# The sink as a 257th score column, and a masking operation that writes the exponential's bias

**Profile.** One profiled execution on the slowest core, in us unless ns is written; L12 is line 12 of the kernel. 1 busy time (PEld: TensorE's weight loads), 2 busy tenths in 40 slices (PEclk: granted clock), 3 DMA queues, 4 the chain that ended last, 5 costly groups with the idle time before them and its releaser, 6 DMA issues. The chain is left out here.

```text
span 2364.7 us, 34822 instructions
## 1 busy us (share of the span) xinstructions
PE 2160.7 (91%) x12285; PEld 1643.1 (69%) x12286; DVE 1576.7 (67%) x1799; ACT 1256.6 (53%) x1477; POOL 542.5 (23%) x522
## 2 busy tenths in 40 slices
PE   5978999797899974999999999999999999999993
PEld 4745888574588833777777777777777777777762
DVE  4487334558733354788767687768788987888872
ACT  3257223425722213677655565556667765667753
POOL 1040000034000032233322232323232332333321
PEclk8989999997999966999999999999999999999996
DMA  7210332621033225999887898889999998999965
GB/s 235 84 32 1 94 108 71 214 81 32 1 96 110 95 98 192 354 373 368 305 281 268 295 317 291 274 296 321 319 345 367 369 327 305 316 325 342 366 226 173
DMA packets 224996, 536.03 MB, mean 227 GB/s; under 512 B 27289, under 2 KB 104378, under 8 KB 224874
## 3 DMA queue, kind: packets, MB, share of 16 engines
q1 hardware_dynamic: 199722, 482.42, 57.1%
q0 software_dynamic: 24784, 52.25, 8.7%
q10 hardware_dynamic: 432, 0.59, 0.1%
HBM read 496.29 MB, written 38.92 MB: 226 GB/s over the span
## 5 line engine op out<-in xcount | busy, mean ns | idle before, releaser
L1294 DVE TENSOR_TENSOR w_lo_e<-raw_e,w_hi_e 128x2048 fp32r<-128x2048 f32 x384 | 872.8, 2290 | 250.3 <-ACT w_hi_e L1163 250.3
L1163 ACT ACTIVATE w_hi_e<-raw_e 128x2048 fp32r<-128x2048 f32 x384 | 727.6, 1911 | 101.4 <-PE banks L1414 98.1
L1409 PE MATMUL banks<-w_hi_e,x_hi 128*128 128x512 f32 x1024 | 335.2, 409 | 21.2 <-issue 18.9
L1409 PE MATMUL banks<-w_hi_e,x_lo 128*128 128x512 f32 x1024 | 322.6, 396 | 0.0
L1414 PE MATMUL banks<-w_lo_e,x_hi 128*128 128x512 f32 x1024 | 280.5, 396 | 0.8 <-DVE w_lo_e L1294 0.8
L448 DVE TENSOR_TENSOR w_lo_m<-raw_m,w_hi_m 128x2048 fp32r<-128x2048 f32 (+2 forms) x56 | 118.2, 2110 | 207.6 <-ACT w_hi_m L443 207.2
L1409 PEld LDWEIGHTS banks<-w_hi_e,x_hi 128*128 128x128 f32 x1024 | 183.4, 190 | 72.9 <-issue 31.1
L1414 PEld LDWEIGHTS banks<-w_lo_e,x_hi 128*128 128x128 f32 x1024 | 192.9, 189 | 47.4 <-DVE w_lo_e L1294 3.0
L1409 PEld LDWEIGHTS banks<-w_hi_e,x_lo 128*128 128x128 f32 x1024 | 194.1, 190 | 45.4
L585 PE MATMUL banks<-h_hi,w_hi_m 128*128 128x512 f32 x496 | 203.6, 410 | 17.3 <-DMA bias_rows<-in_pool_scale 13.2
L587 PE MATMUL banks<-h_hi,w_lo_m 128*128 128x512 f32 x496 | 194.5, 392 | 0.0
(11 more groups left out here) (264 smaller groups left out, 3203.6 us busy)
## 6 DMA issues: line engine op xcount, KB each, us to landing
raw_e<-in_w_up SPq DMA_DIRECT2D x256, 1024.0 KB, 11.0
raw_e<-in_w_down SPq DMA_DIRECT2D x128, 1024.0 KB, 11.9
raw_m<-in_w_in SPq DMA_DIRECT2D x34, 512.0 KB, 5.2
raw_m<-in_w_in SPq DMA_DIRECT2D x12, 1024.0 KB, 6.4
xs<-in_x SPq DMA_DIRECT2D x16, 512.0 KB, 6.1
raw_m<-in_w_attn_br SPq DMA_DIRECT2D x16, 512.0 KB, 4.1
raw_m<-in_w_out SPq DMA_DIRECT2D x8, 1024.0 KB, 5.0
raw_m<-in_w_pool_br SPq DMA_DIRECT2D x16, 256.0 KB, 4.4
```

The source lines that it names most:

```text
L1163: nc.scalar.activation(w_hi[:, h, :], raw[:, r, :], ACT.Copy).then_inc(hi_done, 1)
L1294: nc.vector.tensor_tensor(w_lo[:, h, :], raw[:, r, :], w_hi[:, h, :].bitcast(F32), ALU.subtract).then_inc(lo_done, 1)
L1409: nc.tensor.matmul(ps[:, bank + c, :], m[:, 2 * s + i, :], whi[:, i, 512 * c:512 * c + 512], start=s == 0 and i == 0 and which == 0, stop= ...
```

**Old kernel.**

- time, median of 3 (lowest to highest): 2366.23 us (2365.34 to 2367.62)
- profiled execution: 2366.32 us, span 2364.7 us
- granted TensorE clock, mean: 0.958 of full speed
- busy share of the span: TensorE, VectorE, ScalarE, GpSimd: 91%, 67%, 53%, 23%
- busy in 131 to 200 us (attention, first half): TensorE 52.04, VectorE 64.98, ScalarE 50.61 us of 69.00
- busy in 560 to 625 us (attention, second half): TensorE 53.01, VectorE 60.01, ScalarE 52.53 us of 65.00

**Reference program.**

```python
scores = einsum('bnqhgd,bnkhd->bnhgqk', qb, kb) * (HEAD_DIM ** -0.5)
scores = where(valid, scores, NEG_INF)
sink = broadcast_to(sinks, scores.shape[:-1] + (1,))
probs = softmax(concatenate([scores, sink], axis=-1), axis=-1)[..., :-1]
out = einsum('bnhgqk,bnkhd->bnqhgd', probs, vb)
```

**Change tried.** The masking operation on VectorE now multiplies by -1/8 and reduces with a minimum that starts from the negated sink, so what it accumulates is the exponential's bias, and what it writes is the negated scaled score. The three small operations around it (maximum with the sink, scaling to the bias, addition of the sink's term to the sum) are gone. ScalarE puts the negated sinks of the unit's two heads into column 256 of the score rows, and its exponentials, now with scale -1, run over 257 columns, whose accumulated sum holds the sink's term. The two small exponentials of the sink are gone. Score and probability rows are 257 floats apart, and the scores of odd units have a tile of their own. The transposes read the first 256 columns.

```diff
+    neg_sinks = sb("neg_sinks", [P, HEADS])
...
-    scores = flat[:, 0:1024].rearrange("p (b n) -> p b n", b=2)
-    probs = flat[:, 1024:3072].rearrange("p (b n) -> p b n", b=4)
+    WIDE = 2 * P + 1
+    odd_scores = sb("odd_scores", [P, 2, WIDE])
+    scores = [flat[:, 0:2 * WIDE].rearrange("p (h n) -> p h n", h=2), odd_scores[:]]
+    probs = flat[:, 2 * WIDE:10 * WIDE].rearrange("p (b h n) -> p b h n", b=4, h=2)
...
+            def put_sinks(n):
+
+                if n >= 2:
+                    act.wait_ge(exp_done, hf * UNITS + n - 1)
+                head = 2 * (n % (HEADS // 2))
+                nc.scalar.activation(scores[n % 2][:, :, 2 * P], neg_sinks[:, head:head + 2], ACT.Copy).then_inc(sink_put, 1)
+
+            put_sinks(0)
+            put_sinks(1)
             for n in range(UNITS + 3):
                 if n < UNITS:
                     b = n % 2
                     act.wait_ge(max_done, hf * UNITS + n + 1)
+                    act.wait_ge(sink_put, hf * UNITS + n + 1)
...
                     for hh in range(2):
-                        nc.scalar.activation(probs[:, n % 4, 256 * hh:256 * hh + 256], scores[:, b, 256 * hh:256 * hh + 256],
-                                             ACT.Exp, bias=negmax[:, b, hh:hh + 1], scale=HD ** -0.5,
-                                             accum_out=psum_row[:, b, hh:hh + 1])
-                    for hh in range(2):
-                        head = 2 * (n % (HEADS // 2)) + hh
-                        ins = nc.scalar.activation(sexp[:, b, hh:hh + 1], sinks[:, head:head + 1], ACT.Exp, bias=negmax[:, b, hh:hh + 1])
+                        ins = nc.scalar.activation(probs[:, n % 4, hh, :], scores[b][:, hh, :], ACT.Exp, bias=negmax[:, b, hh:hh + 1],
+                                                   scale=-1.0, accum_out=psum_row[:, b, hh:hh + 1])
                     ins.then_inc(exp_done, 1)
...
+                if 1 <= n < UNITS - 1:
+                    put_sinks(n + 1)
...
-                nc.vector.tensor_scalar(sinks8[:], sinks[:], float(HD) ** 0.5, None, ALU.mult).then_inc(bias_done, 1)
+                nc.vector.tensor_scalar(neg_sinks[:], neg_sinks[:], -1.0, None, ALU.mult).then_inc(bias_done, 1)
...
                     for hh in range(2):
-                        at = slice(256 * hh, 256 * hh + 256)
-                        ins = nc.vector.tensor_tensor_reduce(out=scores[:, b, at], in0=ps[:, (4, 0)[b] + hh, 0:256], in1=mask, scale=1.0,
-                                                             scalar=-3e38, op0=ALU.add, op1=ALU.max, accum_out=smax[:, b, hh:hh + 1])
-                    st.link(ins)
-                    snk = sinks8[:, 2 * p:2 * p + 2]
-                    st.link(nc.vector.tensor_tensor(smax[:, b, :], smax[:, b, :], snk, ALU.max))
-                    nc.vector.tensor_scalar(negmax[:, b, :], smax[:, b, :], -(HD ** -0.5), None, ALU.mult).then_inc(max_done, 1)
+                        ins = nc.vector.tensor_tensor_reduce(out=scores[b][:, hh, 0:2 * P], in0=ps[:, (4, 0)[b] + hh, 0:256], in1=mask,
+                                                             scale=-(HD ** -0.5), scalar=neg_sinks[:, 2 * p + hh:2 * p + hh + 1],
+                                                             op0=ALU.add, op1=ALU.min, accum_out=negmax[:, b, hh:hh + 1])
+                    ins.then_inc(max_done, 1)
...
-                    st.link(nc.vector.tensor_tensor(den[:, b, :], psum_row[:, b, :], sexp[:, b, :], ALU.add))
-                    st.link(nc.vector.reciprocal(rden[:, b, :], den[:, b, :]))
-                    pair = probs[:, m % 4, :].rearrange("p (h n) -> p h n", h=2)
+                    st.link(nc.vector.reciprocal(rden[:, b, :], psum_row[:, b, :]))
+                    pair = probs[:, m % 4, :, 0:2 * P]
```

More of the change, by code:

```diff
@@ L214, in mixer @@
     bv_row, br_row = sb("bv_row", [P, P]), sb("br_row", [P, E])
-    sinks, sinks8 = sb("sinks", [P, HEADS]), sb("sinks8", [P, HEADS])
+    neg_sinks = sb("neg_sinks", [P, HEADS])
     bias_rows, bias = sb("bias_rows", [NB, P]), sb("bias", [P, NB])
@@ L253, in mixer @@
     sumsq, rms, rstd = sb("sumsq", [P, TT]), sb("rms", [P, TT]), sb("rstd", [P, TT])
-    smax, negmax, sexp = sb("smax", [P, 2, 2]), sb("negmax", [P, 2, 2]), sb("sexp", [P, 2, 2])
-    psum_row, den, rden = sb("prob_sum", [P, 2, 2]), sb("den", [P, 2, 2]), sb("rden", [P, 2, 2])
+    negmax = sb("negmax", [P, 2, 2])
+    psum_row, rden = sb("prob_sum", [P, 2, 2]), sb("rden", [P, 2, 2])
     logits = sb("logits", [P, TT, E])
@@ L293, in mixer @@
     rope_ready, rope_done = sem("rope_ready"), sem("rope_done")
-    scored, max_done, exp_done = sem("scored"), sem("max_done"), sem("exp_done")
+    scored, max_done, exp_done, sink_put = sem("scored"), sem("max_done"), sem("exp_done"), sem("sink_put")
     scaled, pt_ready, pt_evac = sem("scaled"), sem("pt_ready"), sem("pt_evac")
@@ L363, in load_constants @@
                   (bv_row[:], b_in[0:1, O_V:O_U].to_broadcast([P, P])), (br_row[:], b_router[0:1, :].to_broadcast([P, E])),
-                  (sinks[:], attn_sinks[0:1, :].to_broadcast([P, HEADS])),
+                  (neg_sinks[:], attn_sinks[0:1, :].to_broadcast([P, HEADS])),
                   (pool_mix[:], pool_w.rearrange("g c d -> c g d")),
@@ L667, in _ @@
                             ins = nc.tensor.transpose(ps[:, (6, 2)[m % 2], c:c + P],
-                                                      probs[:, m % 4, 256 * hh + P * kk:256 * hh + P * kk + P], ident[:])
+                                                      probs[:, m % 4, hh, P * kk:P * kk + P], ident[:])
                     ins.then_inc(pt_ready, 1)
```

**Outcome.** The edit saved 1.5% of the run time.

After the change the kernel takes 2331.5 us (median of four, 2330.78 to 2332.03), before it 2366.05 us (median of four, 2365.34 to 2367.62): 34.5 us less, a ratio of 0.9853 with a 95% interval of 0.9836 to 0.987. The span of the profiled execution went from 2364.7 to 2330.4 us.

The account below looks back on a forecast made before the run. The length of attention's 64 units, set by VectorE, was taken as the bound: from 2.27 to about 1.90 us, 0.37 us less each, 24 us over 64 units, all on the path. Forecast 2343 us, range 2335 to 2353 us.

Parts of the forecast that it names:

- VectorE set the unit before, and no longer would: Attention's steady unit: VectorE sets its 2.27 us; relieved to about 1.77 us, it stops being the limit.
- TensorE, which was to be the next limit: Attention's steady unit after the change: TensorE's untouched 1.88 us takes over as limit, with ScalarE close by at about 1.80 us.
- a steady unit would be 1.90 us, 0.37 us less: Attention's steady stretch: the unit falls from 2.27 us to about 1.90 us, 24 us over 64 units.
- The loop was estimated at 3.8 us: Copy, value product, scores, masking, exponentials, copy over two units of attention: estimated 3.8 us, 1.9 us for each unit.
- the 0.28 us assumed: ScalarE in attention: one two-column copy of 0.28 us replaces two one-column exponentials, 0.46 us together.
- the early units, beside GpSimd's pooling, gain "somewhat more": Attention's early units, beside GpSimd's pooling: they gain somewhat more than the others; no size was given.
- all of it is on the path: All 24 us saved in attention shorten the kernel, since the gating products cannot begin before attention's last output.
- The rival, rows of 257 floats slowing what reads them: Unaligned rows slow scaling, masking or transposes' reads: 0.1 us more per unit, 2372 us; chance of slower by over 0.2%: 0.03.

**Why the direction was right and the size too small.**

The prediction was 2343 us, with 2335 to 2353 us as the range; the kernel takes 2331.5 us, below the range. The gain is 34.5 us where 23 to 24 was forecast.

**The main cause.** Each of the 64 units of attention became shorter, since two stretches of small operations left the path that sets a unit's length. VectorE's three operations on two columns went, and ScalarE's two one-column exponentials. The steady unit fell from 2.276 to 1.946 us, and for 64 units that is 21 us. The rest is almost all in the early units, where GpSimd's pooling runs alongside and holds VectorE's operations up, and the change took out three of the four that are held up. The masking operation that writes the bias, put in alone, gained 16.6 us; the sink as a 257th column, put in alone, gained 16.1 us. With the pooling moved behind attention in both kernels, they were 2406.39 and 2382.0 us, 24.4 us apart instead of 34.5: some 10 us of the gain come only because the pooling runs beside the early units.

**That VectorE set the unit before, and no longer would: right, but not alone.** VectorE had no gap, yet a loop through three engines and two units (ScalarE's copy, value product, scores, masking, exponentials, copy) took 4.56 us, the same 2.28 us a unit. After the change VectorE waits 0.18 us in every second unit for TensorE's scores. TensorE, which was to be the next limit, isn't it alone: it stands idle 0.20 us in every second unit, until ScalarE's copy releases it. With only the masking operation changed to write the bias, VectorE's own 2.01 us appeared in every other interval and the mean was 2.13 us, half of the loop's 4.27 us.

**That a steady unit would be 1.90 us, 0.37 us less: 0.04 us too hopeful.** The loop was estimated at 3.8 us and is 3.91 us. The miss is in the masking operation, taken as unchanged: from the start of one to the start of the next it went from 0.34 to 0.41 us, twice a unit, because its start value is now read for each row. With a constant start value it was back at 0.42 us of duration from 0.48, and the steady unit at 1.90 us. ScalarE's copy of the sinks went the other way: 0.19 us instead of the 0.28 us assumed, off the loop.

**That the early units, beside GpSimd's pooling, gain "somewhat more": this is the step that failed.** The term had no size in the sum, which counted them like the others, at 0.37 us; and the sum began from attention being a stretch in which no other stage's work keeps an engine occupied, where GpSimd's pooling did. The first nine intervals between VectorE's divisions of the probabilities, one a unit, shrank from 27.95 and 28.89 us in the two halves to 20.60 and 19.99 us, 0.90 us each, 9.6 us more in sum than 18 times 0.37 us. With the 1.8 us in each half ahead of the first division, that outweighs the small loss in the steady units.

What makes them long is VectorE's operations. An operation on two columns took 1.27 us beside a GpSimd operation of 1.27 us, and with the pooling out of the way its mean fell from 245 to 160 ns. In the first half of the kernel before, the three small operations and the division together took 9.2 us longer than with the pooling out of the way. The change leaves one of the four, the division, which averages 791 ns after it: 3 us longer in 32 units than its quiet 0.69 us. The sink's maximum, at a mean of 245 ns over the first half against 0.16 us in the steady stretch, would have told it ahead.

The Trainium skill, "SBUF — State Buffer", section "Who interferes with whom", says that VectorE and GpSimd share a pair of ports as an exclusive lock: a VectorE instruction with two inputs in SBUF contends with a GpSimd instruction that reads SBUF, a `tensor_scalar` can contend by a two-port mode, and an instruction with at most one input in SBUF outside these modes does not. By that rule the maximum with the sink, the addition to the sum and the division can wait, and the scaling to the bias in its two-port mode, while masking, which reads one of its tensors from the accumulators, and the reciprocal don't. The trace agrees: the four reached 1.27, 1.03, 1.43 and 1.17 us beside the pooling, and masking took 408 to 419 ns beside it against a mean of 419 ns without it.

**That all of it is on the path: right.** From the first scores to the last value product the halves fell by 16.3 and 17.8 us, 34.0 us in sum, and the span by 34.3 us.

**The rival, rows of 257 floats slowing what reads them: it did not happen.** The steady division takes 0.69 us and a unit's transposes 0.66 us as before, and an exponential over 257 columns has a median of 498 to 502 ns against 494 ns over 256.

**What to carry to other kernels.**

Compare a small operation's mean in the stage with its duration in a quiet stretch before counting what its removal brings: where GpSimd works alongside, an operation of 0.16 us took up to 1.27 us. An engine without a gap can still be waiting: here over 9 us in the first half stood inside VectorE's operations, as duration. When the busiest engine is relieved, follow the loop through the other engines, with its buffers' depth, to find the next limit; it may already be level with the engine. Folding a scaling or a start value into a reduction that runs anyway was cheap here, but the folded operation has to be timed anew.

**What the runs showed of the hardware.**

- An operation of VectorE on two columns, with both inputs in SBUF or a scaling, took up to 1.27 us beside GpSimd's pooling and 0.15 to 0.17 us without it; the division of 128x512 up to 1.70 us against 0.69 us. In the kernel before, a reciprocal and a masking operation that reads the accumulators took the same 0.17 and 0.42 us in both. The pooling itself took 24.8 us alone and 28.9 us beside the units after the change.
- The masking reduction takes 0.42 us from a constant start value and 0.48 us from one read per row.
- With slower units TensorE's granted clock stayed down for longer in the first half. The views of stretches of 4 us (TensorE, weight loads, VectorE, ScalarE, GpSimd busy, then granted clock, DMA share, GB/s), first before, then after:

```profile
126.00:130.00 4.00, 1.22 (x9) 0.76 (x8) 1.78 (x1) 3.34 (x3) 2.92 (x3) 0.92 0.00 0
130.00:134.00 4.00, 2.01 (x8) 1.01 (x8) 3.48 (x14) 2.03 (x9) 3.76 (x4) 0.50 0.65 190
...
138.00:142.00 4.00, 1.67 (x8) 0.71 (x4) 3.86 (x10) 2.66 (x11) 3.76 (x4) 0.50 0.00 0
142.00:146.00 4.00, 3.33 (x16) 1.94 (x16) 3.86 (x10) 1.59 (x8) 3.68 (x5) 0.50 0.02 4
146.00:150.00 4.00, 3.33 (x16) 1.95 (x16) 3.86 (x11) 1.05 (x4) 3.75 (x4) 0.52 0.00 0
150.00:154.00 4.00, 1.88 (x16) 1.15 (x16) 3.86 (x13) 2.52 (x11) 2.63 (x4) 1.00 0.00 0
```

```profile
126.00:130.00 4.00, 1.14 (x8) 0.76 (x8) 1.90 (x1) 3.53 (x5) 3.04 (x3) 0.87 0.00 0
130.00:134.00 4.00, 2.73 (x11) 1.72 (x12) 3.61 (x14) 2.17 (x9) 3.76 (x4) 0.50 0.64 184
...
138.00:142.00 4.00, 4.00 (x24) 2.36 (x22) 3.04 (x8) 2.53 (x11) 3.74 (x4) 0.50 0.01 4
142.00:146.00 4.00, 3.79 (x32) 2.18 (x30) 3.48 (x15) 2.35 (x9) 3.76 (x4) 0.92 0.00 0
```

TensorE was busy for 1.2 us of the 4 us before attention, and the granted clock fell to 0.50, its level of 1.2 GHz. It came back to full speed near 150 us before the change and near 142 us after it. With the pooling held back until after attention it came back near 142 us in the kernel before too (0.93 in 142 to 146 us). At half clock TensorE itself sets the unit for a while: the two intervals of 3.28 and 3.18 us after the change lie there, with VectorE waiting 0.86 and 0.45 us in them.

The early units' gain beyond the steady one still goes through VectorE and hardly through this clock. In the first half of the kernel before, VectorE had no gap over 0.1 us in these intervals though TensorE was at half clock; in the second half it waited once for TensorE, 0.85 us. So by VectorE's waits in the first nine intervals of both halves the low clock cost an estimated 0.85 us before the change and 1.31 us after it.
